# A hybrid decoder step on eight cores: Silu's tiles kept in phase order, seven buffers for convolved blocks, three for block weights, norms applied ahead of additions

## The chip, the cores and the metric

The kernel runs on the 8 cores of one Trainium2 chip. Each core does one of the 8 prompts (2048 tokens) and 16 of the 128 short sequences of 4 new tokens (64 "sample" columns), with all weights; the cores exchange nothing. The metric is device time in microseconds (us) of the slowest core. A core has TensorE (PE), ScalarE (ACT), VectorE (DVE), GpSimd (POOL) and SyncE (SP); POOL and SP also issue the transfers (DMA) here.

## The reference, cut to what matters

The trunk has four layers. Even layers are a pooling and gating mixer (AB), odd ones a convolution module (C), and a squared-ReLU MLP of width 4096 follows each. The change lies in the C layers, in the MLPs and, with one swap of two operations, in the AB layers.

```
def rmsnorm(x, g):      y = x * rsqrt(mean(x*x) + EPS) * g
def conformer_conv_layer(x, hist, g_norm, w_pw1, w_dw, b_dw, ln_g, ln_b, w_pw2):
    h = rmsnorm(x, g_norm)
    z = h @ w_pw1                                  # (B, L, 2*D_CONV)
    glu = z[..., :D_CONV] * sigmoid(z[..., D_CONV:])
    c, new_hist = causal_dwconv(glu, hist, w_dw, b_dw)   # width 31, per channel
    c = silu(layernorm(c, ln_g, ln_b))
    return x + c @ w_pw2, new_hist
def sqrelu_ffn(x, g_norm, w1, w2):
    h = rmsnorm(x, g_norm)
    return x + square(relu(h @ w1)) @ w2
for layer in range(4):   x = (AB if layer % 2 == 0 else C)(x);   x = sqrelu_ffn(x)
y = rmsnorm(x)
```

## The kernel before, in words

Everything is transposed: channels on the 128 partitions (8 groups of 128), tokens along the free axis. `X` holds the residual in fp32 for all 2112 tokens, `A` the bf16 input of the next matmuls, `ring` four pages of weights, `work` small buffers that each layer divides in its own way, `psum` 8 banks of 128x512 fp32. Tokens go in four tiles of 512 and one of 64 (the sample). The program is written out by hand, engine by engine; each engine runs its list in order, and semaphores hold it where a point of another engine must have passed. There is no scheduler.

**A convolution layer.** PE projects (`pe_c`, matmuls all in `mm8`, L631), ACT takes the sigmoid and DVE the product (L1335), which goes to `stage`, a view of `ring`. In it the tokens of a channel stand in *phase order*: token 8s+q stands at row q, column s, so 512 tokens are 8 rows of 64. SP and POOL then shuffle it, in 64 transfers (L583), into 64 *blocks* of 16 channels by 8 phases, so that a convolution of width 31 becomes 5 matmuls with a 128x128 weight per block. DVE builds the five weights of a block (`build`, L1350) into one of two buffers `dgs`, from rows that POOL loads (`load_wP`); PE multiplies (L830, and L833 for the sample); ACT evicts a block with its bias (L1051) into one of `NEV` = 5 buffers `evs`; SP sends it (L444) into `Dv`, the fp32 view of the whole ring, again as channel by 8 rows of phases. ACT's evictions wait for the landing of the block that had the buffer before, and the first five for the write of the new state rows `ncp` to memory (L434), with which they share space. POOL loads the weights of the second projection, `pw2`, at the convolution's start (L602).

**The layer norm over channels.** For each of the 8 channel groups and each tile, DVE copies to bf16 (L1358) and ACT squares (L1042), and PE sums both over channels with a matrix of 1/1024 (`sums`, L809 and L812). Tiles 0 and 1 are summed during the convolution, a group of 8 blocks behind, tiles 2 and 3 between the matmuls of tile 0's projection. Then ACT squares the mean (L1063), DVE subtracts (variance, L1384), ACT takes Ln and Exp (L1068, L1071) for the inverse root, DVE subtracts the mean and multiplies by the root in place (L1391, L1398; four channel groups in one instruction), and ACT applies Silu with gain and bias (L1075) and writes `A`. It writes in token order: reading rows of 64 tokens of one phase, it puts them eight elements apart. PE projects tile by tile (`group`, `pe_project`), DVE adds to `X` (`dve_add`, L1165). The sample goes the same way in small instructions, its blocks by 32 transfers (L449). The norm of the MLP behind it is worked out along with the last tiles: ACT's squares (L891), DVE's sum over channel groups (`dve_add_chunks`, L1144), a matmul of ones (L627), Ln and Exp (L899, L904), and DVE's application `dve_apply` (L1153).

**The MLP.** `hidden(q, ti)` and `outer(q, ti)` alternate on PE over four quarters of the width and five tiles. In the first quarter and the last, DVE applies a later tile's norm one channel group at a time, between the additions of `outer`: add group 0, apply group 0, add group 1, and so on.

## Time and profile before

| | |
|---|---|
| median of the runs shown | 3219.24 us (3 runs, 3005.8 to 3244.81) |
| the profiled execution | 3001.8 us, span 3000.5 on its slowest core |
| PE busy | 2680.3 us, 89% of the span |
| DVE, ACT, POOL busy | 1467.0, 943.3, 207.6 us |
| transfers | 148.57 MB, 50 GB/s on average |
| layer 1 (C): convolution, tail | 811.5 to 905.6, 905.6 to 1040.6 us |

Times inside the execution count from the span's start. Busy shares are averages over unlike stages, so a change is read from the stage it touches: which wait ends last there. In a row of the timeline, the bracket at the end says how long the engine stood idle before it and what ended that; a row can group several instructions alike (x8). An instruction that DVE or ACT issue back to back starts before the end of the one ahead of it, so a row of eight is shorter than eight times its mean.

### The profile page before, as it was taken

What the parts mean: (1) busy time and instruction counts of PE and PEld (TensorE: products, weight loads), DVE (VectorE), ACT (ScalarE), POOL (GpSimd) and SP (SyncE); (2) the same over time, 40 slices, a digit from 0 to 9 for tenths busy, and PEclk for the clock granted to TensorE, in tenths of its full rate; (3) what the DMA queues carried; (4) which work ended last, traced back from release to release, by engine and by line L of the source; (5) the groups of instructions that cost most, each with busy time, mean ns of one, the idle gap of its engine ahead of it and who ended that gap; (6) DMA issues with size and microseconds to landing.
All of it is one profiled execution on the core that took longest, in us unless ns stands there. A gap on an engine that the chain in (4) does not pass through costs nothing.

```text
span 3000.5 us, 41700 instructions; the slowest of 8 cores (2989.6 to 3000.5 us)
## 1 busy us (share of the span) xinstructions
PE 2680.3 (89%) x15375; PEld 1285.2 (43%) x15375; DVE 1467.0 (49%) x2266; ACT 943.3 (31%) x1284; POOL 207.6 (7%) x251
## 2 busy tenths in 40 slices
PE   4999999999674699999999999999995468999997
PEld 2444444444351334444444444444443323444443
DVE  4875434353235554343577554444442555543446
ACT  3432112123238731111334322112332594211122
POOL 2320000000100000000032100000001000000000
PEclk9999999999877899999999999999998689999998
DMA  9153421302650523123030711312217307023003
GB/s 203 28 77 49 57 29 29 57 1 22 109 94 8 88 38 57 13 45 45 3 54 8 118 28 30 57 21 36 17 31 122 62 2 112 8 50 52 6 1 116
DMA packets 169669, 148.57 MB, mean 50 GB/s; under 512 B 66720, under 2 KB 134688, under 8 KB 169376
## 3 DMA queue, kind: packets, MB, share of 16 engines
q0 software_dynamic: 87536, 97.36, 22.4%
q1 hardware_dynamic: 81936, 48.55, 7.8%
q8 instruction: 128, 2.10, 0.3%
q14 instruction: 69, 0.57, 0.1%
HBM read 204.11 MB, written 14.15 MB: 73 GB/s over the span
## 4 chain that ended last, share of the span: by engine, by line
PE 80%; DVE 5%; ACT 5%; DMA 5%; issue 3%; SPq 1%; DVEq 0%; POOL 0%; ACTq 0%; POOLq 0%
PE psum L631 77%; ACT A L1075 4%; DMA ring<-work 2%; PE psum L830 1%; DMA ncp<-work 1%; DMA work<-wsTs 1%; DVE A L1144 1%; DVE A L1153 1%; PE psum L812 1%; PE psum L809 1%; ACT work L919 0%; DVE X L1153 0%; DVE X L1165 0%; ACT work L1051 0%; SPq L444 0%
## 5 line engine op out<-in xcount | busy, mean ns | idle before, releaser
L631 PE MATMUL psum<-A,ring 128*128 128x512 bf16 (+1 forms) x6400 | 1173.4, 344 | 29.0 <-DVE A L1153 20.8
L631 PE MATMUL psum<-work,ring 128*128 128x512 bf16 (+1 forms) x6400 | 1156.3, 342 | 2.5 <-DVE work L1153 2.5
L631 PEld LDWEIGHTS psum<-A,ring 128*128 128x128 bf16 x6400 | 540.9, 98 | 642.7 <-issue 52.4
L631 PEld LDWEIGHTS psum<-work,ring 128*128 128x128 bf16 x6400 | 538.8, 98 | 606.5 <-issue 3.4
L919 ACT ACTIVATE work<-psum 128x512 f32<-128x512 f32 x528 | 315.0, 597 | 1461.5 <-PE psum L631 1452.9
L1165 DVE TENSOR_TENSOR X<-psum,X 128x512 f32<-128x512 f32 x660 | 452.4, 690 | 456.1 <-PE psum L631 455.7
L1189 DVE TENSOR_TENSOR work<-psum,work 128x512 bf16<-128x512 f32 x528 | 362.5, 691 | 576.2 <-ACT work L919 575.9
L631 PE MATMUL psum<-A,work 128*128 128x512 bf16 (+1 forms) x640 | 134.3, 372 | 99.8 <-ACT A L1075 85.4
L830 PE MATMUL psum<-A,work 128*128 128x256 bf16 x640 | 105.8, 307 | 87.0 <-DVE work L1350 47.7
L1075 ACT ACTIVATE A<-ring,pcols_sb 128x512 bf16<-128x512 f32 x64 | 153.5, 2745 | 0.1
L1153 DVE SCALAR_TENSOR_TENSOR A<-X,pcols_sb,n_rt 128x512 bf16<-128x512 f32 x192 | 142.9, 756 | 7.9 <-ACT n_rt L904 7.9
L454 POOL DMA_DIRECT2D ring<-ffn_w x48 | 42.2, 885 | 1313.1 <-PE psum L631 1009.8
L631 PEld LDWEIGHTS psum<-A,work 128*128 128x128 bf16 x640 | 56.9, 104 | 173.1 <-issue 125.8
L891 ACT ACTIVATE A<-X 128x2048 bf16<-128x2048 f32 (+1 forms) x63 | 109.2, 1761 | 42.0 <-DMA X<-xT 30.8
L1335 DVE TENSOR_TENSOR ring<-psum,work 128x512 bf16<-128x512 f32 x64 | 44.2, 691 | 138.8 <-PE psum L631 118.1
L1350 DVE TENSOR_TENSOR work<-blk_sb,work 128x640 bf16<-128x640 bf16 x128 | 61.4, 490 | 98.7 <-PE psum L833 97.9
L830 PEld LDWEIGHTS psum<-A,work 128*128 128x128 bf16 x640 | 60.6, 107 | 108.4 <-issue 93.4
L1051 ACT ACTIVATE work<-psum,pcols_sb 128x256 f32<-128x256 f32 x128 | 55.3, 472 | 142.9 <-PE psum L833 79.0
L1144 DVE TENSOR_TENSOR A<-A 128x2048 bf16<-128x2048 bf16 (+5 forms) x105 | 78.6, 750 | 28.1 <-ACT A L891 20.4
L631 PE MATMUL psum<-ring,A 128*128 128x512 bf16 (+1 forms) x272 | 66.5, 405 | 19.3 <-DVE A L1153 13.3
L1027 ACT ACTIVATE work<-psum 128x512 f32<-128x512 f32 x66 | 39.3, 596 | 139.7 <-PE psum L631 134.9
L572 POOL TENSOR_TENSOR work<-work 128x526 f32<-128x526 f32 (+7 forms) x70 | 74.2, 1059 | 14.7 <-ACT work L993 6.4
(111 smaller groups left out, 993.8 us busy)
## 6 DMA issues: line engine op xcount, KB each, us to landing
ring<-ffn_w POOLq DMA_DIRECT2D x32, 1024.0 KB, 16.7
ring<-ffn_w POOLq DMA_DIRECT2D x16, 2048.0 KB, 19.9
ring<-work SPq DMA_DIRECT2D x128, 128.0 KB, 3.9
ring<-c_w_pw POOLq DMA_DIRECT2D x4, 2048.0 KB, 16.3
yT<-X SPq DMA_DIRECT2D x8, 1024.0 KB, 4.2
ring<-ab_w_in POOLq DMA_DIRECT2D x6, 1024.0 KB, 15.0
X<-xT SPq DMA_DIRECT2D x3, 2048.0 KB, 23.7
A<-ring SPq DMA_DIRECT2D x80, 64.0 KB, 2.5
```

The source lines that it names most:

```text
L572: POOL.e.tensor_tensor(out=sl(dst, lo, L), in0=sl(cur, lo, L), in1=sl(cur, lo - sh, L - sh), op=ALU.add).then_inc(*summed.up((l, T, g, ste ...
L631: ins = PE.e.matmul(out, lhsT=lhs(k), rhs=rhs(k), start=(k == 0), stop=(k == 7), skip_group_check=True)
L830: PE.e.matmul(psum[:, b, 256 * (blk % 2):256 * (blk % 2) + 256], lhsT=dg[:, d, :], rhs=gluP[:, blk, HALO - d:GC - d], start=(d == 0), stop ...
L891: ACT.e.activation(out=norm_dst(key)[:, lo:hi, :], in_=X[:, lo:hi, t.x0:t.x0 + t.n], func=AF.Square).then_inc(*squared.up(key + (hi,)))
L919: ACT.e.activation(out=rbs[n % 2], in_=psum[:, banks.of["h", l, q, ti, j], :], func=AF.Relu).then_inc(*relued.up((l, q, ti, j)))
L1051: ACT.e.activation(out=evs[blk % NEV], in_=psum[:, banks.of["cv", l, blk // 2], 256 * (blk % 2):256 * (blk % 2) + 256], func=AF.Identity, ...
L1075: ACT.e.activation(out=oct_(Av[:, c, 512 * t:512 * t + 512]), in_=cv(c, t), func=AF.Silu, scale=pc(PC_CLG + 8 * i + c), bias=pc(PC_CLB + 8 ...
L1144: DVE.e.tensor_tensor(out=sq[:, 0:w, :], in0=sq[:, 0:w, :], in1=sq[:, w:2 * w, :], op=ALU.add).then_inc(*added.up(key + (w,) if w > 1 else ...
L1153: DVE.e.scalar_tensor_tensor(out=out, in0=x, scalar=pc(norm_gain(key) + c), in1=r, op0=ALU.mult, op1=ALU.mult).then_inc(*normed.up(key + ( ...
L1165: DVE.e.tensor_tensor(out=x, in0=ps, in1=x, op=ALU.add).then_inc(*xnew.up(key))
L1189: DVE.e.tensor_tensor(out=hb[:, j, :] if ti < 4 else hb[:, :, :NS], in0=psum[:, banks.of["h", l, q, ti, j], :] if ti < 4 else smp(psum[:, ...
L1350: DVE.e.tensor_tensor(out=dgs[blk % 2].rearrange("p d (c r) -> p d c r", r=8), in0=blk8[:].unsqueeze(1).to_broadcast([128, ND, 16, 8]), in ...
```

## The change

- Silu writes in phase order (8 rows of 64 in one run each). The projection's columns are then in phase order too, and the addition that follows reads PSUM with a step of 64 elements and writes `X` in token order. The sample's does the same with 4 phases.
- `NEV` is 7. Four of the buffers lie where the last quarter of `pw2` goes, so `pw2` is loaded in two parts, the second once all blocks have landed. There are three `dgs`, and DVE builds two blocks ahead.
- The new state rows and their neighbours move within `work`. ACT's first evictions now wait for the products alone; DVE's `sample_in` (at block 32) waits for the rows' write.
- During the convolution, copies and squares of a channel group come at the end of the next group of blocks instead of its middle, PE's sums at the start of the one after that.
- Behind the convolution, means and roots are applied to two channel groups in one instruction instead of four, tile 0 is finished before tile 1's variance, the Ln and Silu tables are loaded by a one-element instruction ahead of need (`preload`), tile 2's Silu comes before the squares of the next norm, the projection waits for Silu one channel group at a time, and tile 3 is projected ahead of the sample.
- `dve_apply` stands ahead of `dve_add` in the MLP's `outer` and in the AB layers.

```diff
-NEV = 5
+NEV = 7
...
-    evs = [wview(30720 + 1024 * j, [256], F32) for j in range(NEV)]
+    evs = [wview(off + 1024 * j, [256], F32) for off, n in ((30720, 3), (12288, 4)) for j in range(n)]
...
-    dgs = [wview(37888 + 1280 * j, [ND, 128], BF16) for j in range(2)]
+    dgs = [wview(35840 + 1280 * j, [ND, 128], BF16) for j in range(3)]
...
         POOL.wait_ge(*cacc.at((l, 3, 7)))
-        POOL.e.dma_start(out=pw2, in_=w_pw2_d[i].rearrange("(kc p) n -> p kc n", p=128)).then_inc(*d_pw2.up(l, 16))
+        pw2_v = w_pw2_d[i].rearrange("(kc p) n -> p kc n", p=128)
+        POOL.e.dma_start(out=pw2[:, 0:6, :], in_=pw2_v[:, 0:6, :]).then_inc(*d_pw2.up((l, 0), 16))
         for c in range(2, 8):
             POOL.wait_ge(*built.at((l, 8 * c - 9)))
             load_wP(l, c)
+        conv_landed(POOL, l, NB - 1)
+        POOL.e.dma_start(out=pw2[:, 6:8, :], in_=pw2_v[:, 6:8, :]).then_inc(*d_pw2.up((l, 1), 16))
...
@@ PE, convolution @@
-            if blk % 8 == 5 and c:
-                sums(c - 1, (0, 1))
+            if blk % 8 == 1 and c > 1:
+                sums(c - 2, (0, 1))
+        sums(6, (0, 1))
         sums(7, (0, 1))
...
-        def group(t, o, b):
-            pe_take(("p", l, t, o), xnew, ("p", l, t, o), b)
-            mm8(psum[:, b, :], lambda k: pw2[:, k, o * 128:(o + 1) * 128],
-                lambda k: Av[:, k, 512 * t:512 * t + 512]).then_inc(*csum.up(("p", l, t, o)))
+        def group(t, o, b=None):
+            b = pe_take(("p", l, t, o), xnew, ("p", l, t, o), b)
+            for k in range(8):
+                if o == 0:
+                    PE.wait_ge(*silued.at((l, t, k)))
+                    PE.wait_ge(*d_pw2.at((l, k // 6)))
+                ins = PE.e.matmul(psum[:, b, :], lhsT=pw2[:, k, o * 128:(o + 1) * 128],
+                                  rhs=Av[:, k, 512 * t:512 * t + 512], start=(k == 0), stop=(k == 7), skip_group_check=True)
+            ins.then_inc(*csum.up(("p", l, t, o)))
...
@@ ACT, convolution @@
-                ACT.wait_ge(*d_gl.at((l, "p")))
-                ACT.wait_ge(*d_shs.at(l))
+                ACT.wait_ge(*glu.at((l, "new", 7)))
...
-            if blk % 8 == 3 and blk > 8:
+            if blk % 8 == 7 and blk > 8:
                 conv_landed(ACT, l, blk // 8 * 8 - 1)
                 squares(blk // 8 - 1, (0, 1))
...
@@ ACT, Silu @@
-            ACT.wait_ge(*cnorm.at((l, t, c // 4)))
-            ACT.e.activation(out=oct_(Av[:, c, 512 * t:512 * t + 512]), in_=cv(c, t), func=AF.Silu,
+            ACT.wait_ge(*cnorm.at((l, t, c // 2)))
+            ACT.e.activation(out=by8(Av[:, c, 512 * t:512 * t + 512]), in_=cv(c, t), func=AF.Silu,
...
+        def preload(func, key):
+            if len(key) > 1:
+                ACT.wait_ge(*warmed.at(key[1]))
+            ACT.e.activation(out=warm[:], in_=eps_t[:], func=func).then_inc(*warmed.up(key[0]))
...
@@ DVE, dve_add @@
+        if sig is csum:
+            q = 8 if ti < 4 else 4
+            x = x.rearrange("p (s q) -> p s q", q=q) if ti < 4 else x.rearrange("p c (s q) -> p c s q", q=q)
+            ps = ps.rearrange("p (q s) -> p s q", q=q) if ti < 4 else ps.rearrange("p c (q s) -> p c s q", q=q)
         DVE.e.tensor_tensor(out=x, in0=ps, in1=x, op=ALU.add).then_inc(*xnew.up(key))
...
@@ DVE, outer of the MLP; the same swap in dve_ab @@
-                dve_add(oacc, ("o", l, q, ti, o), ti)
                 if key:
                     dve_apply(key, o)
+                dve_add(oacc, ("o", l, q, ti, o), ti)
...
@@ DVE, convolution @@
-            if blk >= 2:
-                DVE.wait_ge(*conv.at((l, blk - 2)))
+            if blk >= 3:
+                DVE.wait_ge(*conv.at((l, blk - 3)))
...
-            if blk % 8 == 3 and blk > 8:
+            if blk % 8 == 7 and blk > 8:
                 conv_landed(DVE, l, blk // 8 * 8 - 1)
                 copies(blk // 8 - 1, (0, 1))
```

The order behind the convolution shows best in the instructions themselves. First ACT in layer 1, from the last squares of the convolution to the first Silu. Before (L1063 squares the mean, L1068 and L1071 are Ln and Exp, L1075 is Silu):

```order
L1042 ACTIVATE work<-ring 128x512 x2
L1063 ACTIVATE work<-psum 128x512 x2
L1068 ACTIVATE work<-work,eps_t 128x512 x2
L1071 ACTIVATE work<-work 128x512 x2
L1075 ACTIVATE A<-ring,pcols_sb 128x8x64 x8
```

And in the changed kernel (L1071 squares the mean there, L1076 and L1079 are Ln and Exp, L1090 loads a table, L1083 is Silu):

```order
L1051 ACTIVATE work<-ring 128x512 x4
L1090 ACTIVATE warm<-eps_t 128x1
L1071 ACTIVATE work<-psum 128x512
L1076 ACTIVATE work<-work,eps_t 128x512
L1079 ACTIVATE work<-work 128x512
L1071 ACTIVATE work<-psum 128x512
L1076 ACTIVATE work<-work,eps_t 128x512
L1079 ACTIVATE work<-work 128x512
L1090 ACTIVATE warm<-eps_t 128x1
L1083 ACTIVATE A<-ring,pcols_sb 128x512 x8
```

Tile 0's root comes ahead of tile 1's squared mean, but Silu of tile 0 still stands behind the root of tile 1. On DVE, at the same place, before (L1384 is the variance, L1391 subtracts the mean, L1398 multiplies by the root):

```order
L1384 TENSOR_TENSOR work<-psum,work 128x512 x2
L1391 TENSOR_TENSOR ring<-ring,psum 128x32x64 x2
L1398 TENSOR_TENSOR ring<-ring,work 128x32x64 x2
L1363 TENSOR_TENSOR work<-psum,pcols_sb 128x512
L1391 TENSOR_TENSOR ring<-ring,psum 128x32x64 x2
L1398 TENSOR_TENSOR ring<-ring,work 128x32x64 x2
```

and in the changed kernel (L1408, L1415, L1422 in the same roles):

```order
L1408 TENSOR_TENSOR work<-psum,work 128x512
L1415 TENSOR_TENSOR ring<-ring,psum 128x16x64 x2
L1422 TENSOR_TENSOR ring<-ring,work 128x16x64
L1415 TENSOR_TENSOR ring<-ring,psum 128x16x64
L1422 TENSOR_TENSOR ring<-ring,work 128x16x64
L1415 TENSOR_TENSOR ring<-ring,psum 128x16x64
L1422 TENSOR_TENSOR ring<-ring,work 128x16x64 x2
L1408 TENSOR_TENSOR work<-psum,work 128x512
```

Tile 1's variance moves behind all eight halves of tile 0 (L1363 there is the sample's). Last, DVE at the end of the layer. Before, additions for tile 2 (L1165) and applications of the MLP's norm to tile 0 (L1153) stand in turn behind the sample's three operations; the last pair is shown, then the sum for tile 1's norm (L1144) and the additions of the sample and of tile 3:

```order
L1165 TENSOR_TENSOR X<-psum,X 128x512
L1153 SCALAR_TENSOR_TENSOR A<-X,pcols_sb,n_rt 128x512
L1144 TENSOR_TENSOR A<-A 128x4x512
L1144 TENSOR_TENSOR A<-A 128x2x512
L1144 TENSOR_TENSOR A<-A 128x512
L1165 TENSOR_TENSOR X<-psum,X 128x8x64
L1165 TENSOR_TENSOR X<-psum,X 128x512 x8
```

and in the changed kernel (L1467, L1469, L1473 the sample's, L1160 the sum, L1169 the application, L1186 the addition):

```order
L1186 TENSOR_TENSOR X<-psum,X 128x512 x8
L1467 TENSOR_TENSOR work<-psum,work 128x64
L1469 TENSOR_TENSOR work<-work,psum 128x512
L1473 TENSOR_TENSOR work<-work 128x512
L1160 TENSOR_TENSOR A<-A 128x4x512
L1160 TENSOR_TENSOR A<-A 128x2x512
L1160 TENSOR_TENSOR A<-A 128x512
L1169 SCALAR_TENSOR_TENSOR A<-X,pcols_sb,n_rt 128x512
L1186 TENSOR_TENSOR X<-psum,X 128x512
```

Tile 2's additions now all come ahead of the sample, and the sum for tile 1's norm ahead of the applications for tile 0.

## Rows read from the trace of the kernel before

**Rows 1.** The page, part 4: the chain that ended last, by line.

```profile
PE psum L631 77%; ACT A L1075 4%; DMA ring<-work 2%; PE psum L830 1%; DMA ncp<-work 1%; DMA work<-wsTs 1%; DVE A L1144 1%; DVE A L1153 1%; PE psum L812 1%; PE psum L809 1%; ACT work L919 0%; DVE X L1153 0%; DVE X L1165 0%; ACT work L1051 0%; SPq L444 0%
```

**Rows 2.** Timeline, layer 1, convolution's start: start, us, engine, line, tiles, count [idle before].

```profile
793.68 0.62 SPq L434 DMA_DIRECT2D ncp<-work  x1
...
811.54 1.93 ACT L1051 ACTIVATE work<-psum,pcols_sb 128x256 f32<-128x256 f32 x5 [23.01 <-DMA ncp<-work]
...
816.68 0.47 ACT L1051 ACTIVATE work<-psum,pcols_sb 128x256 f32<-128x256 f32 x1 [0.63 <-DMA ring<-work]
817.74 0.47 ACT L1051 ACTIVATE work<-psum,pcols_sb 128x256 f32<-128x256 f32 x1 [0.58 <-DMA ring<-work]
```

**Rows 3.** Stages, 815 to 825: busy us of each engine, clock, DMA share, GB/s.

```profile
815.00:825.00 10.00, 4.16 (x56) 3.47 (x54) 2.84 (x7) 4.34 (x9) 0.00 (x0) 0.84 1.12 125
```

**Rows 4.** DMA issues, 740 to 1020: transfer, queue, count, KB each, median us to landing.

```profile
work<-c_w_pw POOLq DMA_DIRECT2D x1, 2048.0 KB, 18.3
...
work<-wP POOLq DMA_DIRECT2D x6, 80.0 KB, 3.9
```

**Rows 5.** Timeline of PE in the convolution: blocks one pair apart.

```profile
832.04 0.71 PE L830 MATMUL psum<-A,work 128*128 128x256 bf16 x5
...
833.60 0.71 PE L830 MATMUL psum<-A,work 128*128 128x256 bf16 x5
```

**Rows 6.** Timeline of ACT and PE in layer 1's tail.

```profile
905.60 1.15 ACT L1042 ACTIVATE work<-ring 128x512 bf16<-128x512 f32 x2 [4.02 <-DMA ring<-work]
...
917.70 18.55 ACT L1075 ACTIVATE A<-ring,pcols_sb 128x512 bf16<-128x512 f32 x8
...
936.50 3.57 PE L631 MATMUL psum<-A,work 128*128 128x512 bf16 x8 [28.42 <-ACT A L1075]
...
944.39 1.89 PE L631 MATMUL psum<-A,work 128*128 128x512 bf16 x8
...
946.98 1.89 PE L631 MATMUL psum<-A,work 128*128 128x512 bf16 x8
...
1040.59 13.98 PE L631 MATMUL psum<-A,ring 128*128 128x512 bf16 x64
```

**Rows 7.** Groups by line and form: busy us, mean ns | idle before.

```profile
L1165 DVE TENSOR_TENSOR X<-psum,X 128x512 f32<-128x512 f32 x660 | 452.4, 690 | 456.1 <-PE psum L631 455.7
...
L1075 ACT ACTIVATE A<-ring,pcols_sb 128x512 bf16<-128x512 f32 x64 | 153.5, 2745 | 0.1
...
L891 ACT ACTIVATE A<-X 128x2048 bf16<-128x2048 f32 x56 | 105.0, 1903 | 39.8 <-DMA X<-xT 30.8 <-DVE X L1165 9.0
...
L1335 DVE TENSOR_TENSOR ring<-psum,work 128x512 bf16<-128x512 f32 x64 | 44.2, 691 | 138.8 <-PE psum L631 118.1 <-ACT work L1027 20.7
...
L1042 ACT ACTIVATE work<-ring 128x512 bf16<-128x512 f32 x64 | 41.1, 688 | 20.4 <-DMA ring<-work 17.4 <-PE psum L812 3.0
...
L1391 DVE TENSOR_TENSOR ring<-ring,psum 128x2048 f32<-128x2048 f32 x16 | 36.0, 2279 | 0.0
...
L1068 ACT ACT_TABLE_LOAD x4 | 5.1, 1283 | 0.6 <-DVE work L1384 0.4
```

**Rows 8.** Timeline of DVE at the end of layer 1: two applications, one sum.

```profile
1020.74 0.74 DVE L1153 SCALAR_TENSOR_TENSOR A<-X,pcols_sb,n_rt 128x512 bf16<-128x512 f32 x1
...
1022.00 0.74 DVE L1153 SCALAR_TENSOR_TENSOR A<-X,pcols_sb,n_rt 128x512 bf16<-128x512 f32 x1
...
1030.22 2.54 DVE L1144 TENSOR_TENSOR A<-A 128x2048 bf16<-128x2048 bf16 x3
```

**Rows 9.** Timeline of PE in the MLPs: first and last gap of each kind.

```profile
251.19 1.02 PE L631 MATMUL psum<-A,ring 128*128 128x512 bf16 x4 [1.60 <-DVE A L1153]
...
310.60 2.03 PE L631 MATMUL psum<-A,ring 128*128 128x64 bf16 x64 [1.14 <-DVE A L1153]
...
2587.76 12.25 PE L631 MATMUL psum<-A,ring 128*128 128x512 bf16 x56 [1.60 <-DVE A L1153]
...
2616.71 2.03 PE L631 MATMUL psum<-A,ring 128*128 128x64 bf16 x64 [1.14 <-DVE A L1153]
```

144 lines of the change are left out of this document (75 added, 69 removed).

## The prediction, made before the changed kernel ran

> **What bounds the kernel now.** The chain of waits [rows 1] comes first: PE's matmuls hold 77% of the span, so four fifths of the 3000.5 us are a wall that this change does not touch. What is left on the chain is ACT's Silu (4%), transfers of convolved blocks (2%) and of the last state rows (1%), and DVE's norm applications. These belong to the two convolution layers, which repeat each other, and to the first quarter of each MLP; the gain has to come from there.
>
> In a convolution layer three stretches count. Call E the moment at which the last convolved block has landed, 905.60 in the first of them [rows 6].
>
> *Start of the convolution.* SP issues the write of the new state rows at 793.68, and ACT, which may evict nothing before these have landed, starts at 811.54 after 23 us of idling [rows 2]. That write shares the DMA engines with the load of the projection's weights, issued at the same time: 2 MB in 18.3 us [rows 4].
>
> *The convolution.* From 811.54 to 905.60 are 94.1 us for 64 blocks, 1.47 us each. PE needs 1.56 us for two blocks while it still waits for block weights [rows 5], half of that. While transfers are backed up, ACT's evictions stand 1.06 us apart, each ended by a landing [rows 2], and the engines are busy at a share over 1 with 125 GB/s [rows 3]: 128 KB per block at that rate is 1.05 us. So there are two limits: landings at 1.06 us per block, and stalls around them that bring it to 1.47.
>
> *The tail,* from E to the first MLP matmul at 1040.59 [rows 6], is 135.0 us. ACT begins Silu at E+12.1, eight of them take 18.6 us, and PE, idle for 28.4 us, starts at E+30.9 [rows 6]. Silu takes 2745 ns, Square with the same read pattern 688 [rows 7]; Silu alone writes in steps of eight elements.
>
> **The change, part by part.** Sums go against the profiled execution's own 3001.8 us, which lies 217 below the median of the runs shown (3219.24) and 4 below their lowest (3005.8); my time is for an execution like the profiled one.
>
> *A. Convolution.* ACT no longer waits for the state rows, and seven blocks are evicted while they are written. They do not arrive sooner: SP's queue keeps its order, and their transfers stand behind that write. It shares the engines with three quarters of the weights instead of all, so I take 2 us off: it lands at 809.5. From there seven blocks are in flight instead of five, Square and the bf16 copies look four blocks later at landings, the sums come later too, and the third weight buffer lets DVE build ahead. Each takes away a stall, none adds work. Landings are late next: 64 × 1.06 = 67.8 us, five loads of 80 KB block weights [rows 4] at 125 GB/s 3.3 us, the last landing about 1 us: E comes at 881.6, **24 us earlier**. Lower bound: only the seven early blocks count, at 1.06 each, 7 to 8 us. Upper bound: PE's pace of 0.78 us per block [rows 5], 809.5 + 50 + 1 = 860.5, 45 us. I take the landings, because their row shows the engines full already with five buffers.
>
> The last quarter of the projection's weights is loaded only at E, a quarter of 18.3 us [rows 4], so it is there at E+6; the first use is at E+18. Were that cover gone, PE would wait there. Sample rows, moved buffers and the wait now in DVE's sample_in cost nothing: the state rows have landed some 30 blocks before.
>
> *B. Tail.* All 512-element instructions are put at 0.69 us [rows 7], a half-size subtraction or product at half of 2.28, 1.14. The new Silu reads as before and writes runs of 64; I price it as the Square, 0.69 (bounds: 0.6 and the old 2.75).
> - ACT: the squares of the last block row, the Ln table (1.28 [rows 7]), the squared mean. DVE's variance of tile 0 ends at E+4.4. The two engines then work in turn, and DVE's eight halves of tile 0 (9.1 us) end at E+13.6. Variance of tile 1 stands behind them, its roots on ACT behind that, the Silu table behind the roots: Silu of tile 0 runs only from E+17.3 to E+22.8. PE's first group ends at E+23 (now E+34.5).
> - DVE has tile 1's eight halves until E+24 before it can copy tiles 2 and 3. PE then goes in rounds of 2.59 us (944.39 to 946.98 [rows 6]); ACT, with two Squares and one Silu (2.1 us), no longer sets them. Eight rounds, the first at half clock (3.57 against 1.89 us for eight matmuls [rows 6]): E+46.
> - Tile 1 is 64 matmuls, 14.0 us as the MLP's first 64 [rows 6]: E+60. Meanwhile DVE has two variances, eight halves and eight additions, 16 us: Silu of tile 2 ends at E+63, PE waits about 2.5. Seven more groups and the sample's sums bring E+77, tile 3 E+91 without a wait: DVE's halves of tile 3 end at E+72.
> - What ends last is DVE. After tile 2's additions (E+80) come the sample's variance, on ACT the Ln table, four short roots, the Silu table, eight short Silus (E+87) and two Squares of 1.90 [rows 7] for the second norm (E+91). DVE's summing for that norm (2.54 [rows 8]) stands ahead of the norm applications of tile 0, so DVE sits idle from E+83 and applies only from E+93.5. Seven pairs of apply and add at 1.26 [rows 8] and one apply: the MLP begins at E+103. PE has been idle by then; 2 us more for half clock.
>
> So the tail is 105 instead of 135, **30 us less** per layer (bounds 22 and 38: one table load and one idle gap per tile more, or DVE's idle stretch not being there).
>
> *C. MLP, and the pooling layers.* PE sat idle for 1.60 us in seven places (first and last in [rows 9]) and 1.14 us in four, each time for the last application of a norm, which DVE did behind the last addition, itself behind PE's last group. Applied first, it is ready while PE does that group: 7 × 1.60 + 4 × 1.14 = **15.8 us** (bounds 8 and 15.8: an application that waits for its root holds back the additions, and these free PSUM). The pooling layers have the same swap; no gap there waits for it, and I count nothing.
>
> *D. Additions.* They now read PSUM with a step of 64 elements and write X in order. The gating product reads PSUM with a step of eight and takes 691 ns, the addition in order 690 [rows 7]: I count nothing. Both ends: no row shows a gain, and a loss of ACT's size for strided writes would be 2745 − 688 = 2.06 us each.
>
> Sum: 3001.8 − 2 × (24 + 30) − 15.8 = **2878 us**.
>
> **Rivals.**
> 1. Landings speed up with depth, and the convolution goes at PE's pace. For it: two limits were seen only with five buffers. Against: the engines' share over 1. Another 21 us per layer: 2836.
> 2. The stalls stay, and only the early blocks are won (8 instead of 24 per layer): another wait, of DVE for its copies or of SP, takes their place. 2910.
> 3. Silu stays slow (the read, not the write, was the price), or the tail hands its gain to DVE: only A and C remain, 2 × 24 + 15.8 = 64 less, 2938. Against: Square with the same read at 688.
> 4. The other side: additions that read PSUM in steps of 256 bytes become slow. Each of 64 additions lies on DVE's path in the tail, but for 1 us of slack in 16 rounds: a surplus of x costs 64x − 16 us. At ACT's 2.06 that is 116 and the time 2994; from x = 2.2 the kernel is slower than now, from 3.1 by over 2%; at 3.4, which makes an addition six times as long as now, 3080. Against: the step of eight is free. The Trainium skill (Advanced Engine Details and Errata, section Memory Cachelines) says that PSUM works in lines of 8 bytes and that neighbours should be contiguous in pairs. By that rule the step of eight should already cost; the trace disagrees at 691 against 690.
>
> **How the numbers follow.** My case 0.62 (its own range 2848 to 2908, from A's and B's bounds taken halfway), rival 1 0.12, rival 2 0.13, rival 3 0.07, rival 4 0.06, half of that over 2%. The range 2835 to 2925 holds my case and rivals 1 and 2, and leaves out 3, 4 and some edges. Two per cent, about what a measurement of this kernel can tell from no change, is 2942 and 3062: faster 0.62 + 0.12 + 0.13 and half of rival 3, 0.91; within 0.06; slower 0.03.
>
> **What would show it.** Right: Silu near 0.69; landings 1.06 us apart through the whole convolution, the DMA share near 1; E about 24 us earlier; PE's first group ending 23 us after E, rounds of 2.6; MLP matmuls from E+103; no idle of 1.60 before the first quarter's hidden matmuls. Wrong: additions over 0.7; PE idle in the convolution while the DMA share is under 0.8; a wait of PE for DMA at the projection's start; an MLP that starts before E+95 or after E+115.

## The result, and the profile after

The changed kernel takes 2860.8 us, the median of four runs (2855.8 to 3240.5); its profiled execution takes 2861.6 us with a span of 2860.6. Four runs of the kernel before have a median of 3112.5 us (3003.7 to 3244.8). In some runs the cores of one die ran at a lower clock and took longer, so every ratio here compares the other runs, and weights_later is read in the table on its undisturbed die alone. The ratio is **0.9515, 95% interval 0.9488 to 0.9543**: 4.85% faster. Against the profiled execution of before (3001.8 us) it is 140 us; the forecast was 124.

The page of after, part 4 (chain of waits by line), answers to [rows 1]:

```profile
PE psum L635 77%; DMA ring<-work 4%; DVE A L1160 1%; DMA work<-wsTs 1%; PE psum L851 1%; DVE A L1169 1%; DVE X L1186 1%; DVE ring L1422 1%; ACT A L900 1%; ACT work L928 1%; PE psum L834 0%; DVE X L1169 0%; DVE ring L1415 0%; PE psum L816 0%; ACT A L1083 0%
```

Silu (now L1083) went from 4% to 0%; the landings of convolved blocks went from 2% to 4%. So Silu no longer bounds the tail, and in the convolution the chain goes more often over a landing.

Groups by line of after, as in [rows 7]: Silu, the additions, the bf16 copies of DVE (with the idle time before them).

```profile
L1083 ACT ACTIVATE A<-ring,pcols_sb 128x512 bf16<-128x512 f32 x64 | 47.2, 800 | 1.3 <-DVE ring L1422 1.3
...
L1186 DVE TENSOR_TENSOR X<-psum,X 128x512 f32<-128x512 f32 x660 | 451.6, 688 | 411.4 <-PE psum L635 390.4 <-PE psum L851 20.5
...
L1379 DVE CAST n_rt<-ring 128x512 bf16<-128x512 f32 x64 | 24.5, 422 | 31.3 <-DMA ring<-work 29.4 <-PE psum L816 1.5
```

Silu takes 0.80 us instead of 2.75. The mean of 688 ns is no answer on the additions by itself, as only 64 of these 660 read PSUM with a step of 64 elements. Those in layer 1's tail take 0.68 to 0.69 us, as the ones in order did there before: no cost. (By the rule on Memory Cachelines in the Trainium skill's Advanced Engine Details and Errata they should have become slower; here too the trace disagrees.) One addition in order, before, and one with the step, after:

```profile
943.80 0.69 DVE L1165 TENSOR_TENSOR X<-psum,X 128x512 f32<-128x512 f32 x1 [1.49 <-PE psum L631]
...
901.08 0.69 DVE L1186 TENSOR_TENSOR X<-psum,X 128x512 f32<-128x512 f32 x1 [2.99 <-PE psum L851]
```

Timeline of after, layer 1 (start, us, engine, line, operation, count, idle before): ACT's seventh eviction and the first that a landing released; three further ones; then the Squares that the last landing E released; PE's first group of the projection; the MLP's first matmuls.

```profile
794.69 0.47 ACT L1059 ACTIVATE work<-psum,pcols_sb 128x256 f32<-128x256 f32 x1 [0.51 <-PE psum L837]
808.17 0.47 ACT L1059 ACTIVATE work<-psum,pcols_sb 128x256 f32<-128x256 f32 x1 [13.00 <-DMA ring<-work]
...
855.06 0.47 ACT L1059 ACTIVATE work<-psum,pcols_sb 128x256 f32<-128x256 f32 x1 [0.51 <-DMA ring<-work]
855.88 0.47 ACT L1059 ACTIVATE work<-psum,pcols_sb 128x256 f32<-128x256 f32 x1 [0.35 <-DMA ring<-work]
856.83 0.47 ACT L1059 ACTIVATE work<-psum,pcols_sb 128x256 f32<-128x256 f32 x1 [0.47 <-DMA ring<-work]
...
871.88 1.15 ACT L1051 ACTIVATE work<-ring 128x512 bf16<-128x512 f32 x2 [4.56 <-DMA ring<-work]
...
889.55 4.01 PE L851 MATMUL psum<-A,work 128*128 128x512 bf16 x6 [15.13 <-ACT A L1083]
...
973.13 12.20 PE L635 MATMUL psum<-A,ring 128*128 128x512 bf16 x49 [5.43 <-DVE A L1169]
```

E is 871.88 (before 905.60 [rows 6]), the MLP begins at E+101.3 (before E+135.0). While transfers are backed up the landings stand 0.8 to 1.1 us apart, 0.95 in the middle, where [rows 2] had 1.06. A window in that stretch (us, busy time of PE, PEld, DVE, ACT, POOL, granted clock, DMA share, GB/s) answers to [rows 3]: the share is as there, but 136 GB/s pass instead of 125.

```profile
852.00:862.00 10.00, 8.19 (x114) 7.09 (x113) 5.41 (x12) 5.30 (x13) 0.00 (x0) 1.00 1.15 136
```

The same view over the longer stretch from ACT's first eviction behind a landing to PE's last block, first before (from 811.54), then after (from 808.17):

```profile
811.54:898.80 87.26, 61.17 (x592) 44.86 (x593) 32.23 (x71) 34.83 (x76) 2.64 (x5) 0.79 0.61 97
808.17:863.98 55.81, 43.61 (x538) 35.94 (x544) 27.84 (x62) 30.39 (x67) 2.65 (x5) 0.93 1.03 137
```

PE stood idle for 26 of 87 us before and for 12 of 56 after. Its matmuls also went faster, one per 81 ns instead of 103, at a granted clock of 0.93 instead of 0.79.

The slowest core is a few us off the others, so the readings below are medians over all eight cores of each profiled execution, taken from these same points of their timelines: *conv* runs from the end of PE's work before the convolution to E, *tail* from E to the MLP's first matmul; each in layer 1 / layer 3.

| kernel | ratio to before, interval | conv, us | tail, us |
|---|---|---|---|
| before | 1 | 112.6 / 112.1 | 133.7 / 134.8 |
| changed | 0.9515 (0.9488–0.9543) | 81.1 / 81.4 | 101.1 / 100.3 |
| silu_alone | 0.9775 (0.9661–0.9890) | 110.8 / 111.0 | 96.8 / 97.4 |
| silu_undone | 0.9776 (0.9753–0.9800) | 82.2 / 82.3 | 139.4 / 139.4 |
| tail_order_again | 0.9488 (0.9472–0.9504) | 80.2 / 78.7 | 98.3 / 98.3 |
| sum_behind | 0.9452 (0.9429–0.9475) | 80.4 / 79.6 | 93.3 / 93.2 |
| early_second_norm | 0.9444 (0.9423–0.9465) | 82.2 / 80.3 | 91.9 / 91.6 |
| five_buffers | 0.9565 (0.9537–0.9593) | 87.2 / 87.3 | 101.4 / 100.6 |
| rows_first | 0.9572 (0.9549–0.9595) | 88.3 / 89.8 | 101.2 / 101.1 |
| sums_undone | 0.9611 (0.9587–0.9634) | 93.6 / 93.2 | 100.3 / 100.9 |
| two_weight_buffers | 0.9520 (0.9497–0.9543) | 80.0 / 78.0 | 100.3 / 100.2 |
| eleven_buffers | 0.9492 (0.9464–0.9519) | 76.3 / 78.7 | 100.4 / 101.3 |
| order_ports | 0.9517 (0.9495–0.9538) | 81.2 / 78.3 | 100.8 / 100.3 |
| rows_behind | 0.9521 (0.9498–0.9544) | 81.4 / 79.9 | 100.8 / 100.6 |
| weights_later (cores 0 to 3) | 0.9529 (0.9507–0.9550) | 81.1 / 78.3 | 101.0 / 100.5 |
| swap_undone | 0.9573 (0.9554–0.9592) | 82.4 / 80.4 | 100.8 / 100.9 |
| best | 0.9373 (0.9357–0.9390) | 69.8 / 70.2 | 91.6 / 91.8 |
| best_rows | 0.9367 (0.9348–0.9385) | 69.9 / 71.0 | 92.1 / 91.2 |
| best_weights | 0.9416 (0.9389–0.9443) | 74.2 / 76.5 | 91.5 / 92.0 |

The convolution gave 31.5 + 30.7 us and the tail 32.6 + 34.5, together 129. The medians of the eight spans differ by 141 us; the other 12 lie outside these two stretches.

### The profile page after: what moved, and what is told of

Same layout as the page of the kernel before. It is cut to its first block, busy times and chain, and to the rows that moved or that the text cites. A ratio compares the mean times of both kernels' runs of the same rounds, so it can differ in the third digit from the quotient of the medians.

```text
span 2860.6 us, 41625 instructions; the slowest of 8 cores (2846.7 to 2860.6 us)
## 1 busy us (share of the span) xinstructions
PE 2637.9 (92%) x15117; PEld 1275.2 (45%) x15375; DVE 1464.5 (51%) x2298; ACT 840.8 (29%) x1288; POOL 209.3 (7%) x253
## 4 chain that ended last, share of the span: by engine, by line
PE 80%; DVE 7%; DMA 5%; issue 4%; ACT 3%; SPq 0%; DVEq 0%; POOL 0%; another core or an unknown queue 0%; ACTq 0%; POOLq 0%
PE psum L635 77%; DMA ring<-work 4%; DVE A L1160 1%; DMA work<-wsTs 1%; PE psum L851 1%; DVE A L1169 1%; DVE X L1186 1%; DVE ring L1422 1%; ACT A L900 1%; ACT work L928 1%; PE psum L834 0%; DVE X L1169 0%; DVE ring L1415 0%; PE psum L816 0%; ACT A L1083 0%
## 5 line engine op out<-in xcount | busy, mean ns | idle before, releaser
L635 PE MATMUL psum<-A,ring 128*128 128x512 bf16 (+1 forms) x6306 | 1169.9, 344 | 31.0 <-DVE A L1169 15.7
L1186 DVE TENSOR_TENSOR X<-psum,X 128x512 f32<-128x512 f32 x660 | 451.6, 688 | 411.4 <-PE psum L635 390.4
L851 PE MATMUL psum<-A,work 128*128 128x512 bf16 x504 | 123.3, 393 | 34.9 <-ACT A L1083 33.2
L1169 DVE SCALAR_TENSOR_TENSOR A<-X,pcols_sb,n_rt 128x512 bf16<-128x512 f32 x192 | 141.0, 746 | 13.5 <-ACT n_rt L913 13.5
L834 PE MATMUL psum<-A,work 128*128 128x256 bf16 x640 | 93.4, 285 | 32.1 <-ACT work L1059 21.8
L1160 DVE TENSOR_TENSOR A<-A 128x2048 bf16<-128x2048 bf16 (+5 forms) x105 | 80.1, 764 | 43.3 <-ACT A L900 36.0
L851 PEld LDWEIGHTS psum<-A,work 128*128 128x128 bf16 x512 | 50.7, 100 | 104.9 <-issue 50.8
L1371 DVE TENSOR_TENSOR work<-blk_sb,work 128x640 bf16<-128x640 bf16 x128 | 60.7, 490 | 65.1 <-PE psum L837 63.7
L635 PE MATMUL psum<-ring,A 128*128 128x512 bf16 (+1 forms) x265 | 65.9, 408 | 18.2 <-DVE A L1169 11.9
L1036 ACT ACTIVATE work<-psum 128x512 f32<-128x512 f32 x66 | 39.4, 597 | 139.4 <-PE psum L635 123.1
L834 PEld LDWEIGHTS psum<-A,work 128*128 128x128 bf16 x640 | 55.3, 100 | 42.9 <-issue 35.0
L1308 DVE TENSOR_SCALAR work<-work 128x512 bf16<-128x512 f32 (+1 forms) x34 | 36.0, 1116 | 33.1 <-ACT work L1011 33.1
## 6 DMA issues: line engine op xcount, KB each, us to landing
ring<-ffn_w POOLq DMA_DIRECT2D x32, 1024.0 KB, 15.7
```

What stands on the lines that cost most here:

```text
L635: ins = PE.e.matmul(out, lhsT=lhs(k), rhs=rhs(k), start=(k == 0), stop=(k == 7), skip_group_check=True)
L834: PE.e.matmul(psum[:, b, 256 * (blk % 2):256 * (blk % 2) + 256], lhsT=dg[:, d, :], rhs=gluP[:, blk, HALO - d:GC - d], start=(d == 0), stop ...
L851: ins = PE.e.matmul(psum[:, b, :], lhsT=pw2[:, k, o * 128:(o + 1) * 128], rhs=Av[:, k, 512 * t:512 * t + 512], start=(k == 0), stop=(k == ...
L1160: DVE.e.tensor_tensor(out=sq[:, 0:w, :], in0=sq[:, 0:w, :], in1=sq[:, w:2 * w, :], op=ALU.add).then_inc(*added.up(key + (w,) if w > 1 else ...
L1169: DVE.e.scalar_tensor_tensor(out=out, in0=x, scalar=pc(norm_gain(key) + c), in1=r, op0=ALU.mult, op1=ALU.mult).then_inc(*normed.up(key + ( ...
L1186: DVE.e.tensor_tensor(out=x, in0=ps, in1=x, op=ALU.add).then_inc(*xnew.up(key))
```

## Experiments on the tail

**silu_alone** and **silu_undone**: Silu's write and the additions' read, added to the kernel before, or taken out of the changed one (- and + change places).

```diff
-out=oct_(Av[:, c, 512 * t:512 * t + 512])
+out=by8(Av[:, c, 512 * t:512 * t + 512])
...
+ps = ps.rearrange("p (q s) -> p s q", q=q)
```

> The kernel before, with Silu writing in phase order and the additions putting it in token order, and nothing else of the change. Theory (the step of eight in Silu's write was its price): Silu falls from 2.7 us to 0.7 to 0.8, the first tile's eight take 6 instead of 18.6 us, and the tail, from the last landed block to the first MLP matmul, comes down from 135 to 110 to 122, since DVE's and the table loads' order is still the old one: 25 to 50 us less, about 2962, ratio 0.984 to 0.992. Rival (the new order of ACT's and DVE's work in the tail is what pays, Silu was covered): under 10 us, ratio above 0.996. Rival (the additions pay for it): they take over 0.8 us and the ratio is 1 or more.

> The changed kernel with Silu writing in token order again and the additions reading in order. Theory: 64 Silus at 2.7 instead of 0.8 us are 122 us of ACT, 61 per layer; what DVE and PE cover of it is about half, so 25 to 35 us per layer come back in the tail: 2911 to 2931, ratio 0.970 to 0.978. Rival (the reordered tail covers Silu): within 8 us of the changed kernel, ratio below 0.955. Rival (Silu is the whole chain of the tail then): 50 us and more per layer, above 2960.

Measured: alone, a tail of 97 instead of 134 us, 37 less in each layer, over the expected 13 to 25; undone, 39 more, over the 25 to 35. The two ratios put it at 67 (interval 33 to 102) and 78 us for the whole kernel. Timelines of ACT, the kernel before with the new Silu (L1075), and the changed kernel without it (L1083): the first tile's eight, and two of the next tile's.

```profile
917.12 5.77 ACT L1075 ACTIVATE A<-ring,pcols_sb 128x512 bf16<-128x512 f32 x8
...
886.97 18.53 ACT L1083 ACTIVATE A<-ring,pcols_sb 128x512 bf16<-128x512 f32 x8
906.34 2.65 ACT L1083 ACTIVATE A<-ring,pcols_sb 128x512 bf16<-128x512 f32 x1
909.83 2.68 ACT L1083 ACTIVATE A<-ring,pcols_sb 128x512 bf16<-128x512 f32 x1
```

The first tile gains 12.8 us at once; then the old Silu, behind two Squares, sets rounds of 3.5 us instead of 2.59, and PE waits for it in tiles 2 and 3 too. So the write in steps of eight was the price. The rest of what the change does in the tail together did not add to this: 101 us with it, 97 without.

**tail_order_again**: the changed kernel with the old order of the tail. The same kernel ran twice: tail_order_undone had 0.9544 with an interval of 0.9494 to 0.9593, which decides nothing.

```diff
-roots((1,))
-preload(AF.Silu, [(l, "silu"), (l, "ln")])
+roots((0, 1))
...
-group(3, o)
+pe_project(csum, ("p", l, 3), pw2, 3)
...
-minus_mean(0, 2)
-times_root(0, 1)
+times_root(0, 1)
```

> The changed kernel with the tail's order of before: halves of four channel blocks, both variances first, no early table loads, the sample rows ahead of tile 3, the first group of a tile behind all eight Silus. Silu stays in phase order, and the convolution stays as changed. Theory (Silu's write is all that the tail gained, since the kernel before with the new Silu alone already had a tail of 98 us): within 5 us of the changed kernel, 2856 to 2867, ratio 0.950 to 0.954. Rival (the order pays a third or more of the prediction's 30 us per layer): 2880 and above. Rival on the other side (the new order costs): 2850 and below.

> The changed kernel with the tail's order of before once more, in more rounds. Theory (the new order costs: behind the sample's Silu wait two Squares, behind these DVE's sum for the second norm, behind it the first tile's applications, and PE is idle meanwhile and restarts at half clock): undisturbed cores had a tail of 96.7 instead of 101 us, and the MLP's first 64 matmuls take 14.0 instead of 16.5 us; about 5 us per layer: 2847 to 2853, ratio 0.948 to 0.951. Rival (the order is worth nothing either way): 2857 to 2864, ratio 0.952 to 0.954. Rival (the order gains): above 2864.

Measured 0.9488: the old order is some 8 us better, as the second theory said. The interval still touches the changed kernel's; the tails decide it, 98.3 us here and 98.4 / 98.6 in tail_order_undone against 101.1 / 100.3, with the MLP's first 64 matmuls back at 13.98 us. **sum_behind** asks which step of the new one is at fault:

```diff
-dve_add_chunks(("f", l, 1))
 for o in range(8):
     dve_apply(("f", l, 0), o)
     add(3, o)
+dve_add_chunks(("f", l, 1))
 add(4, 7)
```

> The changed kernel with one step of the tail back in its old place: DVE's sum for the second norm's second tile comes behind the applications and additions of the third tile, not ahead of them. Theory (this one step makes the new order costly): the applications begin 7 to 9 us earlier, the sum then stands 2.5 us ahead of the MLP: 4 to 6 us earlier and 2 us less at half clock, so 6 to 8 us per layer: 2845 to 2849, ratio 0.948 to 0.949. Rival (PE then waits for the sum itself, whose matmuls stand ahead of the MLP's): within 4 us of the changed kernel. Rival (the whole order is at fault, not this step): 2853 to 2857.

Measured 7 to 8 us less per layer in the tail and 2839.4 us in all, more than the theory; this one step costs more than the whole order, so the other steps gain a little. DVE in the changed kernel (core 6), the sum and the first application behind it; then DVE's first application and its sum in sum_behind (core 4):

```profile
960.95 2.55 DVE L1160 TENSOR_TENSOR A<-A 128x2048 bf16<-128x2048 bf16 x3 [7.83 <-ACT A L900]
963.42 0.74 DVE L1169 SCALAR_TENSOR_TENSOR A<-X,pcols_sb,n_rt 128x512 bf16<-128x512 f32 x1
...
952.33 0.75 DVE L1169 SCALAR_TENSOR_TENSOR A<-X,pcols_sb,n_rt 128x512 bf16<-128x512 f32 x1
...
962.41 2.54 DVE L1160 TENSOR_TENSOR A<-A 128x2048 bf16<-128x2048 bf16 x3
```

The 7.83 us in which DVE waits for ACT's Squares are the idle stretch that the prediction had seen. And they cost once more: PE, out of work, restarts slowly. The MLP's first 64 matmuls on core 4, changed kernel, with the windows there (us, busy time of PE, PEld, DVE, ACT, POOL, granted clock, DMA share, GB/s); then the same 64 in sum_behind:

```profile
970.97 16.53 PE L635 MATMUL psum<-A,ring 128*128 128x512 bf16 x64 [4.54 <-DVE A L1169]
...
971.00:976.00 5.00, 5.00 (x12) 1.74 (x13) 1.68 (x3) 1.35 (x2) 0.00 (x0) 0.50 1.04 174
976.00:981.00 5.00, 5.00 (x24) 2.31 (x23) 2.97 (x6) 3.19 (x6) 0.00 (x0) 0.98 1.09 176
...
965.49 13.97 PE L635 MATMUL psum<-A,ring 128*128 128x512 bf16 x64
```

Behind 4.54 us without work the granted clock is 0.50 (1.2 GHz) for some 5 us: 16.53 against 13.97 us. By the medians of all cores this costs 1.7 us in layer 1 and 2.6 in layer 3.

**early_second_norm** keeps the order and moves Squares and sum ahead (- lines of their old places left out):

```diff
+act_squares(("f", l, 1), 0)
+act_squares(("f", l, 1), 1)
 ACT.wait_ge(*lsum.at((l, "s")))
...
+dve_add_chunks(("f", l, 1))
 DVE.wait_ge(*croot.at((l, "s")))
```

> The changed kernel, with the two Squares of the second norm's second tile ahead of the sample rows' steps on ACT, and its sum on DVE ahead of the sample rows' product, where DVE waits for ACT in any case. Theory (DVE idles while ACT squares, and the first tile's norm applications stand behind that sum): the applications begin 6 to 9 us earlier, the MLP begins 4 to 7 us earlier in each layer: 2848 to 2854, ratio 0.947 to 0.949. Rival (the sample rows' Silu and their projection end last): within 3 us of the changed kernel. Rival (Squares moved ahead hold up the sample's roots by 3.8 us and all that stands behind): slower by 4 us or more.

Measured 9 us less per layer in the tail and 2835 us in all, better than the theory, which had left out the clock: PE now goes from the projection into the MLP without a pause.

## Experiments on the convolution

**five_buffers**, **rows_first**, **sums_undone** and **two_weight_buffers** each undo one part:

```diff
-NEV = 7
+NEV = 5
...
-ACT.wait_ge(*glu.at((l, "new", 7)))
+ACT.wait_ge(*d_gl.at((l, "p")))
+ACT.wait_ge(*d_shs.at(l))
...
-if blk % 8 == 7 and blk > 8:
+if blk % 8 == 3 and blk > 8:
-    sums(c - 2, (0, 1))
+    sums(c - 1, (0, 1))
...
-dg = dgs[blk % 3]
+dg = dgs[blk % 2]
```

> The changed kernel with five buffers for convolved blocks instead of seven. Theory (the landings' pace depends on how many are in flight): with five the landings stand 1.06 us apart again instead of 0.97, and two fewer are evicted ahead: the last landing comes 6 to 9 us later in each layer, 2873 to 2880, ratio 0.956 to 0.959. Rival (the gain in the convolution comes from the early start and the later sums alone, landings go at what the engines move): within 4 us of the changed kernel. Rival (depth is all of it): 25 us and more per layer, above 2910.

> The changed kernel, but ACT again evicts nothing before the state rows have landed (seven buffers stay). Theory (seven blocks evicted during that write save seven landings' worth of filling): the last landing comes 5 to 8 us later in each layer, 2871 to 2878, ratio 0.955 to 0.958. Rival (the transfers stand behind that write in SP's queue in any case, and the early evictions are worth nothing): within 3 us of the changed kernel. Rival (the early start is the whole gain of the convolution): 20 us and more per layer, above 2900.

> The changed kernel with Squares, bf16 copies and sums of a row of blocks back in their old places, four blocks earlier (seven buffers, the early evictions and three weight buffers stay). Theory (DVE, waiting there for landings, holds up the building of weights, and PE with it, 6.5 us per layer by the changed kernel's row and some 23 before): the last landing 8 to 15 us later in each layer, 2877 to 2891, ratio 0.957 to 0.962. Rival (with seven buffers the landings are what counts): within 4 us. Rival (the later sums cost the tail one round, so undoing gains): 2855 and below.

> The changed kernel with two buffers of block weights instead of three, and DVE building one block ahead instead of two. Theory (0.5 us to build against 0.67 us of matmuls per block: two are enough except where DVE copies): 0 to 4 us per layer, 2861 to 2869, ratio 0.951 to 0.954. Rival (the third buffer is what keeps PE at its pace): 8 to 15 us per layer, 2877 to 2891.

Measured per layer: two buffers fewer +6 us, the wait for the state rows +8, the old places of Squares, copies and sums +12, two weight buffers nothing (-1 to -3). 6 + 8 + 12 is 26 of the 31 us; the rest is shown by no run, and may be what the parts do only together. With five buffers the landings near the end stand 1.05 us apart (ACT, five_buffers):

```profile
867.66 0.47 ACT L1059 ACTIVATE work<-psum,pcols_sb 128x256 f32<-128x256 f32 x1 [0.61 <-DMA ring<-work]
868.71 0.47 ACT L1059 ACTIVATE work<-psum,pcols_sb 128x256 f32<-128x256 f32 x1 [0.57 <-DMA ring<-work]
869.76 0.47 ACT L1059 ACTIVATE work<-psum,pcols_sb 128x256 f32<-128x256 f32 x1 [0.58 <-DMA ring<-work]
```

For the sums it is DVE's copies: in sums_undone (core 4, both layers) they wait 81.9 us for landings, in the changed kernel 29.4. PE's sums need these copies, and PE waits 32.9 us for them there, 11.9 in the changed kernel. The theory had named the block weights; for these PE waited 47.7 us in the kernel before, but 2.9 in sums_undone as in the changed kernel.

```profile
L1378 DVE CAST n_rt<-ring 128x512 bf16<-128x512 f32 x64 | 24.5, 422 | 83.5 <-DMA ring<-work 81.9 <-PE psum L816 1.5 <-issue 0.2
```

**eleven_buffers** and **order_ports** go further on (order() stands wherever blk names data, not a place in the sequence):

```diff
-NEV = 7
+NEV = 11
-PE.wait_ge(*d_pw2.at((l, k // 6)))
+PE.wait_ge(*d_pw2.at((l, k // 4)))
...
+def order(blk):
+    return blk // 8 * 8 + (0, 4, 1, 5, 2, 6, 3, 7)[blk % 8]
-rhs=gluP[:, blk, HALO - d:GC - d]
+rhs=gluP[:, order(blk), HALO - d:GC - d]
```

> The changed kernel with eleven buffers for convolved blocks, four of them in a second quarter of the projection's weights, so that half of these weights is loaded at the end of the convolution. Theory (pace by depth): five to seven brought 1.06 to 0.97 us per landing, eleven brings 0.85 to 0.90, and four more blocks are evicted ahead: 5 to 9 us earlier in each layer, 2844 to 2852. Rival (the engines are full at seven): within 4 us of the changed kernel. Rival on the other side (half the weights, 1 MB, land after E+18): PE waits for them 3 to 8 us in each layer, 2865 to 2875.

> The changed kernel with the eight blocks of each row of 128 channels taken in the order 0, 4, 1, 5, 2, 6, 3, 7, so that neighbouring transfers write 16-partition groups that lie 64 partitions apart, not 16. Theory (a transfer into 16 partitions is held up by the ones before it that write through the same ports): more go side by side with the same seven buffers, the landings come less than 0.9 us apart, PE's pace of 0.78 is nearly reached, and the last landing is 6 to 12 us earlier in each layer: 2837 to 2850, ratio 0.944 to 0.948. The Trainium skill (SBUF - State Buffer, section Door 1: The DMA port swizzle) gives 4 of 16 write ports to 16 partitions in a row, the same four to those 32 further on, and others to those 64 further on. Rival (the engines' own throughput, or the number in flight whatever their target, sets the pace): within 4 us of the changed kernel.

Eleven buffers gain 3 to 5 us per layer, less than expected. About 3 of these come ahead of the first landing, where only 1 MB of the projection's weights is loaded instead of 1.5 and the state rows' write lands in 11.4 us instead of 15.7: by the medians that landing comes 3.7 / 2.8 us sooner, and the way from it to E is 1.1 / 1.2 us shorter. So this run does not show what depth beyond seven is worth. The order of blocks gains nothing that the time shows, and its theory is not borne out. One stretch on core 1 of order_ports has landings 0.78 us apart, but core 0 of the same run has 1.03, and core 2 of the changed kernel has 0.78 in the old order (ACT, in this sequence):

```profile
824.59 0.47 ACT L1062 ACTIVATE work<-psum,pcols_sb 128x256 f32<-128x256 f32 x1 [0.33 <-DMA ring<-work]
825.37 0.47 ACT L1062 ACTIVATE work<-psum,pcols_sb 128x256 f32<-128x256 f32 x1 [0.31 <-DMA ring<-work]
826.15 0.47 ACT L1062 ACTIVATE work<-psum,pcols_sb 128x256 f32<-128x256 f32 x1 [0.30 <-DMA ring<-work]
...
826.67 0.47 ACT L1062 ACTIVATE work<-psum,pcols_sb 128x256 f32<-128x256 f32 x1 [0.56 <-DMA ring<-work]
827.70 0.47 ACT L1062 ACTIVATE work<-psum,pcols_sb 128x256 f32<-128x256 f32 x1 [0.56 <-DMA ring<-work]
828.71 0.47 ACT L1062 ACTIVATE work<-psum,pcols_sb 128x256 f32<-128x256 f32 x1 [0.53 <-DMA ring<-work]
...
2206.38 0.47 ACT L1059 ACTIVATE work<-psum,pcols_sb 128x256 f32<-128x256 f32 x1 [0.29 <-DMA ring<-work]
2207.16 0.47 ACT L1059 ACTIVATE work<-psum,pcols_sb 128x256 f32<-128x256 f32 x1 [0.31 <-DMA ring<-work]
2207.95 0.47 ACT L1059 ACTIVATE work<-psum,pcols_sb 128x256 f32<-128x256 f32 x1 [0.32 <-DMA ring<-work]
```

A pace is better read over all cores. Of two neighbouring evictions that both waited for a landing, the second comes 0.94 us behind the first in order_ports (median of 165 pairs), 0.95 in the changed kernel (208), 1.03 in five_buffers (364) and 1.08 before (107). The number of buffers moves this a little, the order of blocks does not. The Trainium skill (SBUF — State Buffer, section Door 1: The DMA port swizzle) gives partitions that lie 64 apart different ports; no run here shows that this sets the pace.

**rows_behind** and **weights_later** test what holds up the first landings, 13 us of waiting:

```diff
+if blk == 7:
+    SP.e.dma_start(out=ncp[i], in_=gl[:, :, 0:32])
...
 load_wP(l, c)
+if c == 4:
+    POOL.e.dma_start(out=pw2[:, 0:6, :], in_=pw2_v[:, 0:6, :])
```

> The changed kernel with SP issuing the write of the state rows behind the first seven transfers of convolved blocks instead of ahead of them. Theory (the first landings stand behind that write in SP's queue, which lands some 15 us after its issue): the first blocks land 10 to 13 us earlier, ACT goes on evicting from about 797, and the last landing comes 5 to 12 us earlier in each layer, the write and the weights then taking their share of the engines from the blocks: 2837 to 2851, ratio 0.945 to 0.949. Rival (the write holds nothing up, the load of the projection's weights on the same engines does): within 4 us of the changed kernel. Rival (the write, now among the blocks, delays those behind it by as much): within 4 us too, but with a second pause behind block 7.

> The changed kernel with the first three quarters of the projection's weights loaded behind block 24 instead of at the convolution's start. Theory (this load, not the write's place in the queue, keeps the engines full until 808): the state rows land some 5 us after their issue, the first block about 3 us later, ACT goes on evicting from about 801, and since the 1.5 MB then fall into a stretch where the DMA share is 0.74, most of it is kept: 4 to 8 us earlier in each layer, 2843 to 2852, ratio 0.946 to 0.950. Rival (the volume is the same and the engines are full later too): within 4 us of the changed kernel. Rival (it collides with the landings at their closest): slower by 4 us or more.

Neither moves the time. In the first the eighth eviction comes at 801.84, but the next landings are 1.8 to 1.9 us apart; in the second (core 3) at 795.05, but the landings slow down when the load comes:

```profile
801.84 0.47 ACT L1060 ACTIVATE work<-psum,pcols_sb 128x256 f32<-128x256 f32 x1 [6.23 <-DMA ring<-work]
803.61 0.47 ACT L1060 ACTIVATE work<-psum,pcols_sb 128x256 f32<-128x256 f32 x1 [1.30 <-DMA ring<-work]
805.50 0.47 ACT L1060 ACTIVATE work<-psum,pcols_sb 128x256 f32<-128x256 f32 x1 [1.42 <-DMA ring<-work]
...
795.05 0.47 ACT L1060 ACTIVATE work<-psum,pcols_sb 128x256 f32<-128x256 f32 x1 [1.28 <-DMA ring<-work]
...
821.59 0.47 ACT L1060 ACTIVATE work<-psum,pcols_sb 128x256 f32<-128x256 f32 x1 [1.39 <-DMA ring<-work]
824.19 0.47 ACT L1060 ACTIVATE work<-psum,pcols_sb 128x256 f32<-128x256 f32 x1 [2.12 <-DMA ring<-work]
```

The DMA issues of the two (KB each, us to landing) show who held whom: the state rows' write lands in 12.6 us beside the load, and in 3.5 without it.

```profile
ncp<-work SPq DMA_DIRECT2D x1, 128.0 KB, 12.6
...
ncp<-work SPq DMA_DIRECT2D x1, 128.0 KB, 3.5
```

By the medians of rows_behind the first landing comes 5 to 6 us sooner, and the way from it to E takes 4 to 6 us longer. So the volume on the engines counts, not the place in SP's queue.

## The swap, and a faster version

**swap_undone** puts the addition ahead of the application again (the same in the pooling layers):

```diff
-dve_apply(key, o)
 dve_add(oacc, ("o", l, q, ti, o), ti)
+dve_apply(key, o)
```

> The changed kernel with the addition ahead of the norm application again, in the MLPs and the pooling layers. Theory (the last application stood behind the last addition): the idle gaps of PE of 1.60 and 1.14 us come back, 7 and 4 of them, 15.8 us: 2874 to 2879, ratio 0.956 to 0.958. Rival (additions held back keep PSUM longer, and the swap costs part of what it gives): under 8 us. Rival (the pooling layers gain too): over 20 us.

The gaps of 1.60 us are back (PE, core 4, one of them):

```profile
254.43 12.25 PE L635 MATMUL psum<-A,ring 128*128 128x512 bf16 x56 [1.60 <-DVE A L1169]
```

Measured 2873.3 us, 12.5 more by the medians and 17 by the ratios; 15.8 lies between.

**best** joins early_second_norm, eleven_buffers, order_ports and one more edit, the first half of the sample's bias addition ahead of DVE's copies. For these PE stood idle in the changed kernel, as its timeline shows:

```profile
832.54 1.04 PE L834 MATMUL psum<-A,work 128*128 128x256 bf16 x5 [3.65 <-DVE work L1386]
```

```diff
-if blk == 32:
+if blk == 31:
     sample_in(0)
```

**best_rows** and **best_weights** add to it the late write of the state rows (behind block 11) and the late load of half the weights.

> The changed kernel with four edits: the second norm's Squares and sum moved ahead (26 us in its own run), eleven buffers (9 to 14 us), the block order 0, 4, 1, 5, 2, 6, 3, 7 (about 2 us), and the first half of the sample rows' bias addition ahead of DVE's copies behind block 31, where PE stands idle for 3.65 us until it is done. Theory (each lies on the path of its own stretch, so they add): 26 + 11 + 2 + 5, 2812 to 2826, ratio 0.938 to 0.943. Rival (in the convolution the edits buy the same idle time, PE being near its pace): 2822 to 2836. Rival (with more blocks out, transfers collide with the weights' load and the tail loses): above 2836.

> The kernel with the four edits (2813.6 us), and the write of the state rows behind the first eleven blocks. Theory (the convolution's first landing comes 10 us earlier, and PE's pace of 0.78 us per block sets the rest): 4 to 10 us earlier in each layer, 2794 to 2806, ratio 0.931 to 0.935. Rival (the write only moves its 15 us to a later place): within 4 us of 2813.6.

> The kernel with the four edits (2813.6 us) with the first half of the weights, 1 MB, loaded behind block 24. Theory: 3 to 7 us earlier in each layer, 2799 to 2808, ratio 0.932 to 0.936. Rival (same volume, same end): within 4 us of 2813.6. Rival (collision): above 2818.

best takes 2813.6 us, 0.9373 of before: the edits add up, with 11 us per layer in the convolution, where eleven buffers had 4 and the order next to nothing by themselves. The sample's addition did not run alone, so how the 11 us divide is not shown. best_rows is the same within its interval, and best_weights slower by 12 us, 4 to 6 per layer in the convolution; that the later load collides with the landings fits this, but was not tested further.

## Why the prediction was right or wrong

**A, the convolution, is the step that failed in size:** 24 us per layer were forecast, 31 measured. The failing term is the way from the state rows' landing at 809.5 to E, 64 × 1.06 + 3.3 + 1 = 72.1 us. The changed kernel has 63.7 from its first landing at 808.17, and 62 by the medians of all cores. The choice behind it is the sentence "I take the landings, because their row shows the engines full already with five buffers". A share over 1 at 125 GB/s [rows 3] was not a limit of the engines: with seven buffers 136 to 137 GB/s pass, and the landings stand 0.95 us apart. The term also has nothing for PE's clock: with fewer stalls a matmul took 81 ns instead of 103. No run separates what the closer landings gave from what the faster PE gave. PE's pace of 0.78 us, the upper bound, was itself a row with waits in it; in the changed kernel five blocks between sums take 0.68 us each (819.37 to 822.75).

Rival 1 was thus partly true: of the 21 us per layer by which it beats the forecast, 7 came. Two details of the step were off as well. The early blocks do stand behind the state rows' write, but moving it gains nothing, since the load of the weights takes the engines either way. And the third weight buffer, named among the removed stalls, removes none once the other edits are in place; the largest part, 12 us, came from the later copies and sums.

**B, the tail, was right in its sum and in its places, but for a mixed reason.** Forecast 30 us less, with E+103 for the MLP and 2 us for the half clock; measured E+101 and about 2 us more in its first matmuls, 31 less net of these. PE's first group ended at E+23.1, the rounds were 2.59 us, DVE's sum began at E+89.1 (forecast E+91). What the sum did not say is where this comes from: Silu alone gives 37, and the moved sum of the second norm takes 8 of that away again. The other steps of the new order return about 5. The prediction had read DVE's idle stretch ahead of that sum, and counted it as a piece of the path, but not as the price of one step of the change. Silu at 0.80 us was a little over the 0.69.

**C, the swap:** 15.8 forecast, 12.5 to 17 measured; the gaps of 1.60 and 1.14 us are gone. **D, the additions:** nothing forecast, nothing measured, which ends rival 4. Rival 2 (only the early blocks count) fails with sums_undone and five_buffers, rival 3 with silu_alone.

The sum by these readings: 2 × (31 + 31) + 15.8 = 140 us, as measured. The forecast's 2878 us was 17 high, 14 of them from A.

## What to carry to other kernels

A full DMA share says that the engines are occupied, not that the bytes could not go faster: before landings are taken as a limit, ask how many are out. Read a pace over all cores, since one run had stretches at 0.78 and at 1.03. Price every moved step by what it stood behind before, not only by where it ends up: one sum moved ahead of eight applications cost 7 to 8 us per layer. And price an idle PE twice: for the wait, and for the lower granted clock behind it.
